# Packing the triangular levels of an RWKV-7 recurrence as 64x32 per unit, with the recurrence's issue order rewritten around them

**Profile.** The page is one execution under the profiler, slowest core; times in us unless marked ns, Lnnn a source line. Parts: engine busy times, 40 slices in busy tenths (PEclk is TensorE's granted clock), DMA queues, the critical chain, the costliest instruction groups (busy, mean ns, idle before and its releaser), DMA issues. The chain is left out here.

```text
span 1640.3 us, 46809 instructions
## 1 busy us (share of the span) xinstructions
PE 1591.8 (97%) x20218; PEld 1301.9 (79%) x20218; DVE 806.8 (49%) x1153; ACT 879.3 (54%) x1833; POOL 498.8 (30%) x354
## 2 busy tenths in 40 slices
PE   8999999999999899999998999999999997999999
PEld 7788888888888788899986777777777876777787
DVE  4344544454445531121226677667677677544432
ACT  6466566656665631222237777777777776224320
POOL 1423221222121012221223456455556456400000
PEclk9999999999999999999999999999999999999999
DMA  6323211122113543433353232232232236286652
GB/s 244 88 82 94 70 51 61 55 73 61 60 43 116 196 134 123 135 105 106 114 174 125 70 93 79 73 93 69 83 87 89 81 97 206 70 318 225 206 173 77
DMA packets 136302, 184.43 MB, mean 112 GB/s; under 512 B 59153, under 2 KB 88337, under 8 KB 135842
## 3 DMA queue, kind: packets, MB, share of 16 engines
q1 hardware_dynamic: 129186, 170.83, 32.3%
q10 hardware_dynamic: 6912, 10.62, 1.8%
HBM read 122.42 MB, written 59.55 MB: 111 GB/s over the span
## 5 line engine op out<-in xcount | busy, mean ns | idle before, releaser
L681 PE MATMUL a_ps_proj<-a_w_hi,a_x_hi 128*128 128x512 f32 x384 | 157.6, 410 | 2.5 <-ACT a_qk L431 1.4
L681 PE MATMUL a_ps_proj<-a_w_hi,a_x_lo 128*128 128x512 f32 x384 | 151.6, 395 | 0.0
L681 PE MATMUL a_ps_proj<-a_w_lo,a_x_hi 128*128 128x512 f32 x384 | 151.1, 393 | 0.0
L584 DVE SCALAR_TENSOR_TENSOR a_stage<-a_ps_s,a_new_bias 128x256 f32<-128x256 f32 x64 | 27.2, 425 | 241.5 <-PE a_ps_s L708 235.8
L2529 PE MATMUL r_ps_gate<-gate_w_hi,gate_x_hi 128*128 128x512 f32 x272 | 119.2, 438 | 5.2 <-PEq L66 3.4
L1187 DVE SCALAR_TENSOR_TENSOR j_out<-j_ps,j_rest,j_part 128x512 f32<-128x512 f32 (+2 forms) x45 | 29.0, 644 | 184.0 <-ACT j_last_cols L1131 139.1
L2529 PE MATMUL r_ps_gate<-gate_w_lo,gate_x_hi 128*128 128x512 f32 x272 | 111.6, 410 | 0.0
L360 POOL TENSOR_TENSOR a_xT<-a_xT,a_row 128x1024 f32<-128x1024 f32 x17 | 40.4, 2374 | 228.2 <-DMA a_row<-scratch_rstd 220.0
L469 ACT ACTIVATE a_stage<-a_stage,a_small 128x640 f32<-128x640 f32 (+4 forms) x128 | 95.8, 751 | 1.5 <-DVE a_small L592 1.5
L1061 POOL TENSOR_TENSOR j_v_prev<-j_v_prev,shift_x 128x512 f32<-128x512 f32 x17 | 22.2, 1307 | 228.3 <-DMA j_v_prev<-scratch_v_raw 216.7
L1129 ACT ACTIVATE j_part<-j_last_cols,j_shift_in 128x1 f32<-128x1 f32 x45 | 13.2, 294 | 141.7 <-PE j_ps L1220 141.7
(11 more groups left out here) (414 smaller groups left out, 4677.6 us busy)
## 6 DMA issues: line engine op xcount, KB each, us to landing
a_xT<-in_x_T SPq DMA_DIRECT2D x17, 512.0 KB, 3.4
scratch_xT<-a_xT SPq DMA_DIRECT2D x17, 512.0 KB, 2.6
raw<-scratch_xT SPq DMA_DIRECT2D x17, 512.0 KB, 4.8
scratch_gates<-r_gate_out SPq DMA_DIRECT2D x34, 256.0 KB, 2.4
z_gate<-scratch_gates SPq DMA_DIRECT2D x17, 512.0 KB, 4.6
a_x<-in_x_prompt SPq DMA_DIRECT2D x16, 512.0 KB, 3.6
o_x<-in_x_prompt SPq DMA_DIRECT2D x14, 512.0 KB, 4.9
out_y_prompt<-o_y SPq DMA_DIRECT2D x14, 512.0 KB, 2.9
```

Of the source, the lines that this page charges most:

```text
L584: nc.vector.scalar_tensor_tensor(out=out[:, :, OLD:WIN], in0=ps_new, scalar=SCALE, in1=new_bias[:, 2 * c:2 * c + 2, :], op0=ALU.mult, op1= ...
L681: mm = nc.tensor.matmul(ps_proj[:], a[n % 2][:, k, :], w[:, k, g * AW:(g + 1) * AW], start=(k == 0 and i == 0), stop=(k == KT - 1 and i == 2))
```

**Starting point.**

| | before |
|---|---|
| time, median of 3 runs | 1639.85 us (1639.38 to 1644.26) |
| span of the profiled execution | 1640.3 us |
| TensorE (PE) busy, matmuls | 1591.8 us, 97% |
| weight loads (PEld) busy | 1301.9 us, 79% |
| VectorE (DVE) busy | 806.8 us, 49% |
| ScalarE (ACT) busy | 879.3 us, 54% |
| GpSimd (POOL) busy | 498.8 us, 30% |

**Task.**

```python
def wkv_scan(r, decay, k, v, kk, a, state0):
    def step(S, inp):
        r_t, w_t, k_t, v_t, kk_t, a_t = inp
        sa = jnp.einsum('bhij,bhj->bhi', S, -kk_t)
        S = (S * w_t[:, :, None, :] + sa[..., None] * (kk_t * a_t)[:, :, None, :]
             + v_t[..., None] * k_t[:, :, None, :])
        y = jnp.einsum('bhij,bhj->bhi', S, r_t)
        return S, y
```

**Modification.** The inverse is built only up to blocks of 32, as its two diagonal blocks packed side by side in 64x32 per unit (`z_blk`, `y_blk`); the fifth level then computes the one block of 32x32 below them out of the upper right block of the matrix (`off`), and writes it beside the diagonal blocks, which are spread back into 64x64 (`z_mat`). W's mask is written by two instructions, which repeat each 32 columns for both blocks. The turn for the next W is now behind the copy of Z, where before the next W used the copy and Z used the turned one. The keys of all engines are new: each step of each level has its own, and the gate projection is cut into nine blocks in place of ten. The number of matmuls in W and in Z is the same.

```diff
+BLK = 32
-        z_mat, y_mat = ([sb(n, [P, UNITS, CH])[:], second(3, i, 2).rearrange("p (m l) -> p m l", m=UNITS)]
-                        for i, n in enumerate(("z_mat", "y_mat")))
+        z_mat, yz = ([sb(n, [P, UNITS, CH])[:], second(3, i, 2).rearrange("p (m l) -> p m l", m=UNITS)]
+                     for i, n in enumerate(("z_mat", "yz")))
+        y_blk, z_blk = ([x.rearrange("p m l -> p (m l)")[:, i * UNITS * BLK:(i + 1) * UNITS * BLK].rearrange("p (m l) -> p m l", m=UNITS) for x in yz]
+                        for i in range(2))
...
+        def over_blocks(ap):
+
+            units = ap.shape[1] // BLK
+            return ap.rearrange("p (m o l) -> p m o l", m=units, o=1).broadcast_to([P, units, 2, BLK])
+
+        def in_blocks(ap, units):
+
+            return ap.rearrange("p (o k l) -> p o k l", o=1, k=2).broadcast_to([P, units, 2, BLK])
...
-        LEVEL_AT, CHAIN_AT = 4.1, (20.5, 26.85)
-        GRAM_AT = (25.05, 28.15)
+        LEVEL_AT = {"p": ((0, 0.3, 1.2, 1.8, 2.3), (2.9, 3.4, 4.3, 4.9, 5.3), (6.5, 7, 7.8, 8.3, 8.75), (9.3, 9.85, 10.7, 11.7, 12.6),
+                          (14.1, 14.8, 15, 15.8)),
+                    "s": tuple(tuple(4.1 * l + x for x in (0, 1.2, 2.1, 3.2, 3.3)) for l in range(3))}
+        LEVEL_W, LEVEL_MASK, LEVEL_Z, LEVEL_COPY, LEVEL_TURN = range(5)
...
-        GATE_BLOCKS = (((1.1, 5), (3.2, 5), (5.2, 5), (7.3, 5), (9.3, 4)), ((13.4, 4), (17.5, 4), (19.6, 4), (23.6, 4), (28.9, 8)))
+        GATE_BLOCKS = (((0.1, 4), (1.5, 5), (3.2, 4), (4.7, 7), (8.1, 4)), ((11, 13), (17.3, 2), (19.9, 2), (23, 7)))
...
# ScalarE, back()
-                    nc.scalar.activation(y_mat[u][:].rearrange("p (n m) l -> p n (m l)", n=NCH), ps_q, ACT.Copy).then_inc(y_ready, 1)
-                    act.wait_ge(y_ready, (LP - 1) * t + l + 1)
+                    nc.scalar.activation(by_banks(z_blk[u]), ps_z, ACT.Copy).then_inc(z_copied, 1)
+                    act.wait_ge(z_copied, (LP - 1) * t + l + 1)
                     for g in range(2):
-                        last = nc.scalar.activation(y_cross[half(1 - g)], y_mat[u][half(g), units_of(CROSSED), :], ACT.Copy)
-                    last.then_inc(y_crossed, 1)
+                        last = nc.scalar.activation(crossed_z(t)[half(1 - g)], z_blk[u][half(g), units_of(CROSSED)], ACT.Copy)
+                    last.then_inc(z_ready, 1)
...
# VectorE, back()
-                    nc.vector.tensor_tensor(w_mat.rearrange("p (n m) l -> p n m l", n=NCH), ps_w.rearrange("p n (m l) -> p n m l", m=PAIRS),
-                                            level.rearrange("p (n m) l -> p n m l", n=NCH), ALU.mult).then_inc(w_ready, 1)
+                    if l < len(WIDTHS) - 1:
+                        for n in range(NCH):
+                            last = nc.vector.tensor_tensor(w_mat[:, units_of(n)].rearrange("p m (k l) -> p m k l", k=2), over_blocks(ps_w[:, n]),
+                                                           in_blocks(const("levels")[:, l * CH:(l + 1) * CH], PAIRS), ALU.mult)
+                        last.then_inc(w_ready, 1)
+                    else:
+                        nc.vector.tensor_scalar(w_low[:, 0:UNITS * BLK].rearrange("p (n w) -> p n w", n=NCH), ps_w, const("lower"), None,
+                                                ALU.mult).then_inc(w_ready, 1)
                     if l < L - 1:
...
-                        nc.vector.transpose(z_mat[u][:, units_of(1 - CROSSED), :].rearrange("p m l -> p (m l)"),
-                                            y_mat[u][:, units_of(1 - CROSSED), :].rearrange("p m l -> p (m l)"))
-                        dve.wait_ge(y_crossed, (LP - 1) * t + l + 1)
-                        nc.vector.transpose(crossed_z(t).rearrange("p m l -> p (m l)"),
-                                            y_cross.rearrange("p m l -> p (m l)")).then_inc(z_ready, 1)
+                        dve.wait_ge(z_copied, (LP - 1) * t + l + 1)
+                        nc.vector.transpose(y_blk[u].rearrange("p m l -> p (m l)"), z_blk[u].rearrange("p m l -> p (m l)")).then_inc(y_ready, 1)
+                    if l == len(WIDTHS) - 2:
+                        yield 14.2
+                        wait(dve, u_written, 2 * (t - 1))
+                        nc.vector.tensor_tensor(z_mat[u].rearrange("p m (k l) -> p m k l", k=2), over_blocks(z_blk[u].rearrange("p m l -> p (m l)")),
+                                                in_blocks(const("block"), UNITS), ALU.mult).then_inc(ready["z_spread"], 1)
...
# TensorE, back()
-                                last = nc.tensor.matmul(ps_level[half(side(n, g)), level_cols(n, c)], bm[u][half(g), unit(n, c), 0, :],
-                                                        y_mat[u][half(g), unit(n, c), :], start=True, stop=True)
+                                k = unit(n, c)
+                                a = bm[u][half(g), k, 0, :] if l < len(WIDTHS) - 1 else off[half(g), k * BLK:(k + 2) * BLK]
+                                last = nc.tensor.matmul(ps_level[half(side(n, g)), level_cols(n, 0, c)], a, y_blk[u][half(g), k, :], start=True, stop=True)
...
-                                z, w = crossed_z(t)[at, c, :] if n == CROSSED else z_mat[u][at, unit(n, c), :], w_mat[at, unit(n, c), :]
-                                q_cols = level_cols(n, PAIRS + c)
-                                last = nc.tensor.matmul(ps_level[half(g), q_cols], z if l < L - 1 else w, w if l < L - 1 else z, start=True, stop=True)
+                                k = unit(n, c)
+                                w = w_mat[at, k, :] if l < len(WIDTHS) - 1 else w_low[at, k * BLK:(k + 2) * BLK]
+                                z = crossed_z(t)[at, c, :] if n == CROSSED else z_blk[u][at, k, :]
+                                last = nc.tensor.matmul(ps_level[half(g), level_cols(n, 1, c)], w, z, start=True, stop=True)
```

More of the change, by code:

```diff
@@ L819, in shape_constants @@
            "stream_cols": np.broadcast_to((np.arange(NS // 2)[:, None] == t // SL).reshape(1, -1), (P, NS // 2 * HD)),
-           "eye": s == t, "pairs": (s // 2 == t // 2) & (s <= t)}
+           "eye": s == t, "pairs": ((s % BLK // 2 == t // 2) & (s % BLK <= t))[:, 0:BLK], "upper": s < BLK, "lower": s >= BLK,
+           "block": s // BLK == t // BLK}
     for mode, size in (("p", CH), ("s", SL)):
@@ L823, in shape_constants @@
         out[f"gram_{mode}"] = np.concatenate([same & (s < t), same & (s <= t)], 1)
+        if mode == "p":
+            out["near_p"] = np.concatenate([same & (s < t) & (s // BLK == t // BLK), same & (s <= t)], 1)
         out[f"run_{mode}"] = np.broadcast_to(np.arange(PAIRS * P)[None, :] % size != 0, (P, PAIRS * P))
     out["levels"] = np.concatenate([(s // w == t // w) & (s % w >= w // 2) & (t % w < w // 2) | (s == t)
-                                    for w in WIDTHS], 1)
+                                    for w in WIDTHS[:-1]], 1)
     return {k: np.ascontiguousarray(v, np.float32) for k, v in out.items()}
@@ L1332, in rwkv_phase, with level_cols, by_banks, crossed_z @@
         level_banks = ps_level[:].rearrange("p (n k w) -> p n k w", n=NCH, k=2)
-        ps_w, ps_q = level_banks[:, :, 0, :], level_banks[:, :, 1, :]
+        ps_w, ps_z = (level_banks[:, :, i, 0:PAIRS * BLK] for i in range(2))
         ps_u, ps_streams = ps_level[:, 0:512], ps_level[:, 512:1024]
         CROSSED = 1
-        def crossed_z(t):
-            return y_mat[1][:, 0:PAIRS, :] if t == DEC else z_cross
         def side(n, g):
             return 1 - g if n == CROSSED else g
-        def level_cols(n, c):
-            return slice(n * 512 + c * CH, n * 512 + (c + 1) * CH)
+        def level_cols(n, k, c):
+            at = n * 512 + k * 256 + c * BLK
+            return slice(at, at + BLK)
+        def by_banks(ap):
+            return ap.rearrange("p (n m) l -> p n (m l)", n=NCH)
+        def crossed_z(t):
+            return y_blk[1][:, 0:PAIRS, :] if t == DEC else z_cross[t % 2]
         def param(name):
@@ L1900, in front @@
                     if name == "k_tok":
-                        yield 14
                         ps, read = written(act, t, "bonus")
                         nc.scalar.activation(bonus[u][:], ps[:, 0:2 * UNITS].rearrange("p (m o) -> p m o", o=2)[:, :, 0], ACT.Copy).then_inc(read, 1)
-                    yield {"k_tok": 22.9, "b_tok": 24.1}[name]
+                    yield {"k_tok": 16.6, "b_tok": 17.8}[name]
                     ps, read = written(act, t, name)
                     nc.scalar.activation(buf[u][:].rearrange("p m d -> p (m d)"), ps[:], ACT.Copy).then_inc(read, 1)
-                yield 31.3
+                yield 25.4
                 need(act, t, "z2")
+                wait(act, q_written, LP * (t if t == DEC else t - 1))
                 for g in range(2):
-                    last = nc.scalar.activation(crossed_z(t)[half(1 - g)], z_mat[u][half(g), units_of(CROSSED), :], ACT.Copy)
+                    last = nc.scalar.activation(crossed_z(t)[half(1 - g)], z_blk[u][half(g), units_of(CROSSED), :], ACT.Copy)
```

(53 more changed lines are left out.)

153 lines of the change are left out of this document (78 added, 75 removed).

**Estimate beforehand.** TensorE's own stream was taken to bound the recurrence; shorter tails, one gate block fewer and most of its idle time gave 0.9 us a tile, 14 us for 16 tiles, so 1624 us was predicted, with 1592 to 1641.

**Effect.** New time over old: 1.0040, so close to no change.

The kernel after takes 1649.41 us (median of 7 runs, six of them from 1646.08 to 1652.6) against 1641.69 us before (1639.38 to 1644.61) measured beside it: ratio 1.0040, 95% interval 1.0024 to 1.0057. It is slower by 7.7 us, where 1624 us was forecast. One of the seven executions after was a slow one of 3871.6 us, which the ratio leaves out.

A forecast was written before the change was run, and what follows sets the result against it.

The forecast's parts named there:

- shorter tails of ten blocks: W and Z: only their tails shrink, by an estimated 0.03 us a block, 0.3 us for ten blocks.
- one gate block fewer: TensorE's stream: one change between small and full matmuls is saved, worth 0.3 us.
- most of the 0.29 us that TensorE idles: TensorE's idle time in one period: the new order may win most of the 0.29 us.
- The columns don't set the pace of W and Z: W and Z keep their pace with half the columns; otherwise 2.3 us a tile more, near 1588 us, one in eight.
- A shorter chain between the engines is worth little: Recurrence: matmuls are busy 30.21 of 30.5 us, so only what leaves TensorE's stream counts.
- The other side: Turn before next W, two-instruction mask, fewer gates between: some 0.4 us wait a level; at 1 us a tile net, 1656 us.

**Why the prediction was wrong.**

The main cause: the change takes next to nothing off TensorE, which sets the pace of the recurrence, and it makes the chain of the other engines longer. Half the moving columns are worth 0.02 us of 0.62 in each block of small matmuls. Meanwhile W, the first of a level's two blocks, now needs VectorE's turn (a transpose); before, W used ScalarE's copy at once, and only Z, the second block, needed the turn. The new order wins the longer chain back and nothing beyond it: the shortest period of a tile is 30.07 us where it was 30.05. The kernel took 1649.41 us against 1641.69. The two profiled executions differ by 10.5 us (1650.8 and 1640.3): 4.8 us lie in the 15 periods of the prompt tiles (464.8 and 460.0), and 5.3 us between the first W and the second solve of the decode tile, the last of the recurrence (46.5 and 41.2).

With the packed levels alone, in the old order, the kernel took 1666.69 us against 1641.14, ratio 1.0164. Its 15 periods were 481.4 us, 1.4 us more a tile.

Point by point. The forecast added up 0.9 us a tile: 0.3 from shorter tails of ten blocks, 0.3 from one gate block fewer, and most of the 0.29 us that TensorE idles. From 1639.85 us that sum gives 1626; the forecast said 1624.

- **The columns don't set the pace of W and Z: right.** W to the next product went from 0.62 to 0.60 us with half the columns. The forecast had 0.03 us for each of ten blocks; it is 0.02. TensorE's busy time over the whole execution is 1593.9 us, where it was 1591.8. The Trainium skill's page "TensorE: Matmul & The Clock Gate", section "Back-to-back issue gap", gives one spacing for all matmuls of 1 to 64 columns. By that rule halving 64 columns saves nothing, and the trace agrees, with the 0.02 us.
- **One gate block fewer saves 0.3 us a tile: the price holds, the saving is used up.** A gate block is a run of the large matmuls that fill TensorE's waits. The levels now hold six of them in place of eight and became shorter by 1.05 us at equal work, of which two changes at 0.3 explain 0.6. But 1.15 us came back behind the levels. A new gate block ahead of the second state product costs 0.32 us, with TensorE busy throughout. Another 0.62 us came back ahead of the first solve: the block that turns `bt` and `kt` stood there before and covered ScalarE's copy; the new order moved it into the levels, and TensorE now waits for two copies of ScalarE. The last 0.21 us is before the next tile's first W.
- **A shorter chain between the engines is worth little, and most of the idle time can be won: this is the step that failed.** Since matmuls were busy for 30.21 of 30.50 us, I treated the chain as slack and counted what leaves TensorE's stream as won; the waits that the change opens were put at nothing in the sum. That TensorE is busy says that the waits are covered by exactly this filling, not that there is room. In an undisturbed stretch of 30.10 us TensorE idled 0.46 us after and 0.20 before, 0.33 of the 0.46 in the one wait for ScalarE ahead of the first solve.
- **The other side, the turn ahead of the next W, was named and priced elsewhere.** It stood at 0.4 us a level, 1656 us. In the packed kernel in the old order the price came mostly from two VectorE instructions ahead of turns, the state's decay and the first step's mask, which took 1.49 and 1.39 us in place of 0.42, because GpSimd worked beside them. With just these two moved apart from GpSimd's work the kernel took 1643.49 us against 1640.05, ratio 1.0020, and the median period went from 32.1 to 30.5 us. Before, the decay was stretched in the same way, 1.50 us, and hidden, since only Z waited for the turn.
- **Disturbed tiles were not in the forecast.** With four gate products put between the first state product and the first solve the kernel took 1645.15 us against 1641.14, ratio 1.0025 (1.0012 to 1.0037) where the change as it is has 1.0040 (1.0024 to 1.0057). The intervals overlap, so the times alone don't show a gain. The shortest period stayed at 30.1 us; the 15 periods together went from 464.8 to 460.5 us, in one execution each. That fits tiles that are disturbed and have no filling left where it strikes, and is not shown beyond that.
- **The last two tiles were not in the forecast either.** From the last prompt tile's first solve to the decode tile's second, the profiled execution took 60.1 us where it took 54.1. In the decode tile the second level's W had started 0.72 us after TensorE's work, on ScalarE's copy. Now Z of the first level waits 2.33 us for a mask behind VectorE's other work, W waits 1.65 us for a late copy and the turn, and then W runs at half clock (1.08 us in place of 0.67). Moving the other engines' work there moved the wait: 5.26 us before the first W with the weight splits early, 4.34 us before the second with them late. The times were 1646.96 and 1644.53 us, ratios 1.0037 and 1.0028, and neither differs clearly from the 1.0025 without these moves.

What stays open: every kernel with the packed levels stayed 3.4 us or more above the kernel before, the best 1643.49 against 1640.05 us. In that one the prompt tiles took no more than before (459.2 us for 15 periods, 460.0 before), while the decode tile's first step was still held beside GpSimd and its first W waited 4.4 us, where it was 2.05. So the trace places what is left in the decode tile, but no run took it away alone, nor were the two edits of that kernel tried in the kernel before. Single executions of one kernel also differ by several microseconds.

**What to carry to other kernels.**

Before shrinking a matmul's moving side, read from two rows of the trace with different widths whether the width sets the pace; where records of 64, 32 and 2 columns have nearly the same spacing, as here, narrowing them saves next to nothing. When a change makes an operation wait for an engine that it didn't wait for before, list everything that stands ahead on that engine with its longest duration in the trace, not its mean: what was stretched and hidden before is now on the path. And a busy engine with filling between its waits isn't free of them: after a change, look where the filling now stands, and what each block of it covered where it stood.

**What the runs showed of the hardware.**

VectorE's elementwise instructions with both operands in SBUF stretch while GpSimd works. The state's decay takes 0.42 us alone and 1.49 us beside GpSimd, and ended 0.28 us after GpSimd's instruction (1153.83 to 1153.55 us); beside two longer ones the first step's two instructions took 2.57 and 2.45 us, and the second again ended 0.28 us after GpSimd's last (1381.78 to 1381.50). Held instructions of 512 columns in place of 256 ended 0.55 us after GpSimd's (1149.60 to 1149.05 in the packed kernel with the old order). That difference of 0.27 us is the one between such instructions alone (0.68 and 0.42 us), so a held instruction seems to do all its columns after GpSimd's has ended. The masks that read PSUM (0.76 us for two) and the turns (0.43 to 0.45 us) kept their time beside GpSimd. The Trainium skill's page "SBUF — State Buffer", section "Who interferes with whom", says that a VectorE instruction with two inputs in SBUF contends with a GpSimd instruction that reads SBUF, and that the ports which the two engines share are an exclusive lock. The trace agrees, with the 0.28 us.

The granted clock fell to half (1.2 in place of 2.4 GHz) at the decode tile, in or right behind waits of TensorE: for 3.4 us before, with a wait of 2.05 us; for 10.2 us after, behind waits of 2.33 and 1.65 us; and for 13.7 us with the wait of 5.26 us. A wait there costs more than itself: over 31 us from 1383 us on, the mean clock was 0.83 of full after and 0.96 before. The page of the kernel before doesn't show its 3.4 us: a slice there is 41 us long, and its digit 9 means 90% or more, so the clock wasn't full in every slice.
